# An encoder layer with long convolutions beside mLSTM heads: another order of the convolution streams, and of their table loads

### What does this kernel compute?

```python
def hyena_mix(x1, x2, v, kspec, bias):
    L = v.shape[1]
    def long_conv(z, ks, d):
        zf = jnp.fft.rfft(z, n=2 * L, axis=1)
        return jnp.fft.irfft(zf * ks[None], n=2 * L, axis=1)[:, :L] + d * z
    z = x1 * long_conv(v, kspec[:, 0], bias[0])
    return x2 * long_conv(z, kspec[:, 1], bias[1])

def mlstm_chunkwise(q, k, v, ig, fg):
    ...
    num = inter[..., None] * jnp.einsum('bhctk,cbhkv->bhctv', q, C_prev) \
        + jnp.einsum('bhcts,bhcsv->bhctv', Sm, v)
    den = inter * jnp.einsum('bhctk,cbhk->bhct', q, n_prev) + jnp.sum(Sm, axis=-1)
    h = num / jnp.maximum(jnp.abs(den), jnp.exp(-m_t))[..., None]
```

### What does the change do?

The order of the turns and the points at which they are joined are changed, and the loads follow: the sample's half is split and loaded first, and its inner table (1.5 MB) goes ahead of the prompt's (3 MB). No instruction is added or removed. The join of (1, 0), after which stream 1's input is loaded, moves from product 28 to 31; the split of stream 1 still follows product 31.

```diff
-    turns = [(0, 0), (0, 2), (0, 3), (1, 0), (1, 2), (1, 3), (0, 1), (1, 1)]
+    turns = [(0, 2), (0, 0), (0, 3), (1, 2), (1, 0), (1, 3), (0, 1), (1, 1)]
...
-    turn_at = {(0, 0): 12, (0, 2): 16, (0, 3): 20, (1, 0): 28, (1, 2): 32, (1, 3): 36}
+    turn_at = {(0, 2): 8, (0, 0): 16, (0, 3): 20, (1, 2): 24, (1, 0): 31, (1, 3): 36}
...
-    for st in (0, 2, 3):
+    for st in (2, 0, 3):
         split_all(0, st)
...
-                load_z(0)
+                load_z(2)
...
+                load_z(0)
                 load_head(0)
-                load_z(2)
                 load_z(3)
...
-                        if args == (0, 0, nts[0] - 1):
-                            for s in range(len(SEQS)):
+                        if args == (0, 2, nts[1] - 1):
+                            for s in (1, 0):
                                 sp.dma_start(tab[s][:, :, :, :, :], inner_tab[s]).then_inc(tab_loaded[s], 16)
-                                if s == 0:
+                                if s == 1:
                                     for g in range(ring):
                                         load_k(g)
...
+                            load_gate(0, 2)
                             load_gate(0, 0)
-                            load_gate(0, 2)
```

### What does the profiler show before the change?

How to read it: one execution, slowest core, us unless ns; L and a number is a source line. 1 busy time by engine, 2 the same in 40 slices (tenths; PEclk the granted TensorE clock), 3 DMA queues, 4 the chain that set the end, 5 groups by cost and what they waited for, 6 DMA issues and landing times. The chain is left out here.

```text
span 2758.3 us, 26967 instructions
## 1 busy us (share of the span) xinstructions
PE 2365.0 (86%) x10324; PEld 1903.1 (69%) x10324; DVE 1159.3 (42%) x1504; ACT 727.6 (26%) x1047; POOL 262.1 (10%) x174
## 2 busy tenths in 40 slices
PE   5999999934797578877778789999999996699898
PEld 4888888811585467656556578888888885588686
DVE  4222221155777277765623433333333333322332
ACT  5222221123222333334312332111221121312321
POOL 0000000003334043232000000000000000000000
PEclk9999999965898799989789889999999998899999
DMA  4222222213132676654244211111111111534542
GB/s 131 77 76 65 76 69 69 73 39 97 35 65 65 216 224 177 195 172 136 65 160 152 63 42 53 55 59 53 53 53 61 64 53 44 154 105 115 152 140 83
DMA packets 189030, 264.78 MB, mean 96 GB/s; under 512 B 11127, under 2 KB 133879, under 8 KB 188568
## 3 DMA queue, kind: packets, MB, share of 16 engines
q1 hardware_dynamic: 177704, 214.18, 26.6%
q0 software_dynamic: 10096, 46.40, 4.6%
q10 hardware_dynamic: 1152, 3.15, 0.3%
HBM read 171.21 MB, written 67.32 MB: 86 GB/s over the span
## 5 line engine op out<-in xcount | busy, mean ns | idle before, releaser
L128 PE MATMUL up_acc<-up_h_hi,up_w_hi 128*128 128x512 f32 x1056 | 412.0, 390 | 3.0 <-DVE up_w_lo L474 3.0
L130 PE MATMUL up_acc<-up_h_hi,up_w_lo 128*128 128x512 f32 x1056 | 411.8, 390 | 0.0
L129 PE MATMUL up_acc<-up_h_lo,up_w_hi 128*128 128x512 f32 x1056 | 411.8, 390 | 0.0
L245 DVE SCALAR_TENSOR_TENSOR up_u<-up_acc,up_conv_par,up_u 128x1023 f32<-128x1023 f32 x88 | 85.4, 1012 | 463.2 <-ACT up_u L462 463.2
L128 PE MATMUL in_acc<-in_h_hi,in_w_hi 128*128 128x512 f32 x696 | 273.0, 392 | 3.1 <-DVE in_w_lo L343 3.1
L130 PE MATMUL in_acc<-in_h_hi,in_w_lo 128*128 128x512 f32 x696 | 271.4, 390 | 0.0
L129 PE MATMUL in_acc<-in_h_lo,in_w_hi 128*128 128x512 f32 x696 | 271.4, 390 | 0.0
L128 PE MATMUL down_acc<-down_w_hi,down_s_hi 128*128 128x512 f32 x528 | 209.6, 397 | 53.7 <-DVE down_w_lo L640 41.4
L128 PEld LDWEIGHTS up_acc<-up_h_hi,up_w_hi 128*128 128x128 f32 x1056 | 198.9, 188 | 44.7 <-issue 3.4
L129 PEld LDWEIGHTS up_acc<-up_h_lo,up_w_hi 128*128 128x128 f32 x1056 | 198.9, 188 | 41.4
L130 PEld LDWEIGHTS up_acc<-up_h_hi,up_w_lo 128*128 128x128 f32 x1056 | 198.8, 188 | 41.4
(11 more groups left out here) (234 smaller groups left out, 3575.7 us busy)
## 6 DMA issues: line engine op xcount, KB each, us to landing
down_s_raw<-g_scratch SPq DMA_DIRECT2D x24, 1408.0 KB, 6.8
up_w_raw<-arg_w_up_t SPq DMA_DIRECT2D x44, 512.0 KB, 3.5
g_scratch<-up_prod POOLq DMA_DIRECT2D x22, 768.0 KB, 3.5
in_w_raw<-arg_w_in_t SPq DMA_DIRECT2D x29, 512.0 KB, 3.6
tok_scratch<-in_out POOLq DMA_DIRECT2D x16, 768.0 KB, 4.9
mix_classes<-mix_split SPq DMA_DIRECT2D x48, 256.0 KB, 4.8
mix_kf<-k_scratch SPq DMA_DIRECT2D x48, 256.0 KB, 2.9
mix_split<-mix_classes SPq DMA_DIRECT2D x48, 256.0 KB, 4.8
```

Source lines behind the costliest of these rows:

```text
L128: pe.matmul(out, w_hi, x_hi, start=first, stop=False)
L129: pe.matmul(out, w_hi, x_lo, start=False, stop=False)
L130: return pe.matmul(out, w_lo, x_hi, start=False, stop=last)
L245: dve.scalar_tensor_tensor(u[:, t0 + 1:t0 + n], acc[:, t0:t0 + n - 1], w_prev, u[:, t0 + 1:t0 + n], ALU.mult, ALU.add).then_inc(half_step, 1)
```

### What were the times without the change?

| | |
|---|---|
| median of 3 runs | 2763.15 us |
| the profiled execution | 2759.94 us, span 2758.3 us |
| mean granted TensorE clock | 0.926 |
| busy in the span: PE, DVE, ACT, POOL | 86%, 42%, 26%, 10% |
| the changed stage | from 917 us (first load) to about 1378 us (last transpose of a stream) |

### What did the forecast say?

The prediction took TensorE's fixed list as the bound: unchanged matmul work plus the waits between. Its terms, 1 - 5 + 7 = +3 us, gave about 2766 us, with a range of 2751 to 2780 us.

### Did it help?

Change in run time: +0.69%.

The changed kernel took 2781.81 us (median of 5 runs, 2779.00 to 2783.57) against 2763.15 us, a ratio of 1.0069 with a 95% interval of 1.0053 to 1.0086. The forecast was 2766 us with a range of 2751 to 2780 us, and slower had been given a chance of 0.33: the side was the one that the sum gave, and the time lies just outside the range.

A forecast was written before the change was run, and what follows sets the result against it.

The forecast's parts named there:

- the sum: Whole changed stage: 1 us lost at the start, 5 us won and 7 us lost at joins, +3 us net.
- At the start nothing is likely to be won: Stage's opening loads: loading the smaller table first frees no wait; the first head's later loads lose 0 to 2 us.
- The step on what is lost later: Load of stream 1's input after (1, 0): TensorE's 2.96 us wait grows by up to 9 us, taken as 7.
- The step on what is won: Joins of (1, 2) and (1, 3), now twelve products apart: 7.18 us wait goes, perhaps 2 us returns, net 5 won.
- The other waits on VectorE: Where head steps meet products: 22.4 and 21.8 us, including the join's wait, reshuffled by some 5 us either way.

### Why was the prediction wrong, and what it had right?

**Main cause.** The changed kernel took 2781.81 us where 2763.15 us stood before, and most of that loss is its opening, the sample's half first. With the opening alone put back (loads, splits and shuffles in the old order, the turns still in the new one) the kernel took 2763.08 us, 1.0020 of the kernel before (interval 1.0007 to 1.0033), where the changed kernel is at 1.0069 (1.0053 to 1.0086): 0.0049, or about 13.5 us of the 19 us. TensorE's idle time up to the first forward product of turn (0, 3), order 0 of stream 3, was 38.3 us before, 48.9 us changed and 36.8 us with the opening back. The new opening turned the lists of two other engines round: on GpSimd a mask came 26 us later, with TensorE waiting 16.0 us behind it, and on SyncE a spectrum was asked for 8.9 us later. The rest fits stream 0's longer way to stream 1: with the opening back and stream 1's input also loaded early the kernel took 2759.95 us, 1.0004 of the kernel before (0.9990 to 1.0017).

**The step that failed: "At the start nothing is likely to be won", with 0 to 2 us lost.** That no wait on a table stood there to be won was right. The loss was about 13 us, not the 1 us that the sum had, because the step looked only at the opening loads, and not at what the new order does to the lists of GpSimd and SyncE. Three delays showed:
- ScalarE began later. TensorE's first wait for it ended 26.3 us after the stage's first load, 23.7 us before the change (944.78 - 918.52 and 940.65 - 917.00). These 2.6 us are about what had been allowed for.
- GpSimd's list turned round. The first gate's preparation now stands before the mask of head job 1, waits until 992.6 us for its rows, and the mask is done at 1002 us instead of 976 us; ScalarE stood 20.1 us and TensorE 16.0 us behind it. The kernel before with only its mask put behind its first gate took 2769.02 us, 1.0049.
- SyncE's list turned round. The prompt's 2 MB of shuffles, once issued while little else moved, now follow the tables: 3.40 MB moved between 970 and 985 us where 5.57 MB had, and the spectrum for the fourth product was asked for 8.9 us later. With the mask alone put right the kernel stayed at 1.0072, VectorE waiting 8.1 us for that spectrum where it had waited 4.0 us.

The last two overlap. The mask holds the second inverse product until 1003.6 us; with the mask right the spectrum holds the fourth until 1004.7 us, where that one had begun at 996.8 us before the change. So undoing the mask alone took 4.8 us of idle time away, not 16.0 us. That the old opening undoes all of it is shown. The shuffles' place was not put back alone: with the mask right the first stretch idles 44.1 us, with the whole opening back 36.8 us, and of these 7.3 us the waits at the start make up 3.1 us (28.5 against 25.4 us) and the wait behind the spectrum 2.2 us (9.24 against 7.02 us). How much of that is the shuffles' place stays open.

**The step on what is lost later was right in kind, and short.** The wait for stream 1's input was to grow by up to 9 us; it grew from 2.96 to 11.52 us, 8.6 us. Loading that input early in two halves brought the changed kernel from 1.0069 to 1.0046, and the kernel with the old opening from 1.0020 to 1.0004, which points to 4 to 6 us. In neither pair do the intervals lie apart, but TensorE's idle time between the first forward products of (0, 3) and (0, 1) fell both times, by 6.9 and 5.7 us; a wait of 4.3 us for a head's tile took the place of the rest. What the sum left out is the wait for stream 0's shuffles back ahead of its two joins, which had not been waited for before: 2.5 us at (0, 0), and 6.3 us at (1, 0), whose join moved closer to its last product (27 and 31, where it had been 23 and 28).

**The step on what is won was about right.** The wait of 7.18 us at the join of (1, 3) was to go, with 2 us coming back at (1, 2): 5 us net. It fell to 3.30 us, 1.2 us came back at (1, 2), and the last stretch idles 3.8 us less. The other waits on VectorE were to shift by some 5 us either way. The two groups, 22.4 and 21.8 us before, were 18.6 and 13.4 us after; of that fall 3.9 us is the join of (1, 3), and 6.9 us is the fourth product's wait in the opening, which the longer wait behind the mask swallowed.

So the forecast of +3 us had 1 us for the opening where 10.6 us of idle time, and about 13.5 us in the measured time, were due. With the opening put back the rest of the change cost about 5.5 us (1.0020), where the sum without its opening term had 2 us. That the sum pointed to the right side is in part luck: the larger part of the loss came from a step that it had at almost nothing.

### What carries over to other kernels?

When one list orders the work of all engines, write out what a reordering does to each engine's own list, the idle ones above all: a mask of 2.5 us on an engine that is 10% busy stopped ScalarE for 20 us because it came to stand behind a step that waits for a DMA. Look also at which transfers come to stand behind the big tables: here 2 MB of shuffles did, and landed after 12.8 us instead of 3.7 us (medians). And if an undo brings back much less than its wait was long, look for a second delay that ends at the same moment before dropping the theory; undo both.

### What did the runs show of the hardware that was not expected?

DMA engines that show the same busy share can move much less: 227 GB/s at a share of 1.08 against 371 GB/s at 1.07, both over 970 to 985 us. In the slower one the prompt's SBUF-to-SBUF shuffles were in flight (issued from 957.4 to 968.9 us, median 12.8 us to landing, where those of the kernel before, issued from 940.5 to 951.2 us, took 3.7 us), and four of the sample's behind them (14.3 us). Shuffles in flight do not by themselves tell the two apart: in the faster one the sample's eight, issued from 960.7 to 969.8 us, were still landing (median 8.5 us). The prompt's write every eighth partition, the sample's every fourth; whether that is the reason was not tried. The Trainium skill, "DMA: Bandwidth & Descriptors" (Queues, rings and completion order), says that each DMA engine takes the descriptors of a ring in their order; that fits the late landing of the prompt's shuffles behind 4.5 MB of tables, as all of it went through SyncE's queue.

The same matmuls of the stage took between 344 and 355 us of TensorE's busy time from one kernel's trace to the next, with a granted clock of 0.86 to 0.89 over the stage, and single executions of the kernel before lay between 2747 and 2767 us. Effects of 5 us could be placed by idle time; in time their intervals still overlapped with a dozen executions of each kernel.
